# Last mixer tiles: T of tile 15 in its own buffer, y of tiles 11 to 15 over SyncE, output in four transfers

### What is the reference?

```python
h = jnp.concatenate([meta, x], axis=1)                      # 272 x 2048
hn = rms_norm(h, norm_mix)
u = (hn @ w_in).reshape(b, t, 128, 16)
# per group: state space scan with 64 complex states, y = C x + D u
z = jax.nn.gelu(y.reshape(b, t, 2048))
vg = z @ w_glu                                              # 2048 x 4096
h = h + vg[..., :2048] * jax.nn.sigmoid(vg[..., 2048:])
# top-1 of 4 groups, top-2 of its 8 experts, gated MLP 2048 -> 512 -> 2048
for e in range(32):
    hid = jax.nn.silu(xt @ w_gate[e]) * (xt @ w_up[e])
    out = out + gates[:, e:e + 1] * (hid @ w_down[e])
h = rms_norm(h + out, norm_final)[:, 16:]
```

### What was edited?

T of tile 15 gets a buffer t_last, cleared like the other two; its fetch no longer waits for y_product of tile 13. For tiles 11 to 15 y is sent and fetched by SyncE at the end of the turn of its loop with the same m, through one DRAM buffer for each tile, and SyncE waits for each send to land before it issues the fetch. GpSimd keeps tiles 0 to 10. The output goes out as four transfers of 128 partitions x 1024 columns, where it was eight of 32 partitions x 2048 columns.

```diff
--- before.py
+++ after.py
@@ -60,6 +60,7 @@
 UNIT = 4096
 EPS = 1e-6
 ROUND = 12582912.0
+Y_SP = 11
 TWO_PI = 6.2831845
 INV_2PI = 1.0 / (2.0 * math.pi)
 EXP_FLOOR = -32.0
@@ -146,6 +147,7 @@
         small = [y_sb[i // 8].rearrange("p g c -> p (g c)")[:, NS * (i % 4):NS * (i % 4) + NS] if i % 8 < 4
                  else s5b(NS) for i in range(16)]
         gain_rows = s5b(P)
+        t_last = s5b(GT, P)
         rs_u = s5b(T)
 
         nat = carver(REG3, CONST)
@@ -265,7 +267,7 @@
 
 
         u_dram = [nc.dram_tensor(f"u_dram{i}", (P, T), F32).ap() for i in range(2)]
-        y_dram = [nc.dram_tensor(f"y_dram{i}", (P, N), F32).ap() for i in range(2)]
+        y_dram = [nc.dram_tensor(f"y_dram{i}", (P, N), F32).ap() for i in range(2 + KT - Y_SP)]
         k_dram = [nc.dram_tensor(f"k_dram{i}", (H, GT, L * H), F32).ap() for i in range(2)]
         x_steps = a["x"].rearrange("b (c s) d -> (b s) c d", s=L)
         w_in = a["s5_w_in"].rearrange("a (k p) (n w) -> p (a n) k w", p=P, w=256)
@@ -295,6 +297,9 @@
 
         def flat(v):
             return v.rearrange("p g c -> p (g c)")
+
+        def t_of(m, j):
+            return t_last if isinstance(m, int) and m == KT - 1 else t_sb[j % 2]
 
         def z_of(m):
             return zT[:, bass.ds(m, 1), :].rearrange("p a t -> p (a t)")
@@ -341,19 +346,19 @@
                                  u_dram[j % 2].rearrange("(g h) (s c) -> s h g c", g=GT, s=L)[s]
                                  ).then_inc(s_uch, 16)
 
-            def y_send(m, j, done):
+            def y_send(m, j):
 
 
                 sp.wait_ge(s_yev, m + 1)
-                need(sp, s_ych, (m - 1) * (16 * GT))
-                sp.dma_start(y_dram[j % 2], flat(y_sb[j % 2])).then_inc(done, 16)
-
-            def y_fetch(m, j, done):
-
+                sp.dma_start(y_dram[2 + m - Y_SP], flat(y_sb[j % 2])).then_inc(s_ylout, 16)
+
+            def y_fetch(m, j):
+
+                sp.wait_ge(s_ylout, (m - Y_SP + 1) * 16)
                 for g in range(GT):
                     sp.dma_start(z_of(m)[H * g:H * g + H].rearrange("h (t c) -> h t c", t=L),
-                                 y_dram[j % 2].rearrange("(t h) (g c) -> g h t c", t=L, g=GT)[g]
-                                 ).then_inc(done, 16)
+                                 y_dram[2 + m - Y_SP].rearrange("(t h) (g c) -> g h t c", t=L, g=GT)[g]
+                                 ).then_inc(s_ylast, 16)
 
             def k_send(m, j):
 
@@ -381,13 +386,12 @@
                     k_send(m + 2, j + 2)
                 if m + 3 < KT:
                     u_fetch(m + 3, j + 3)
-
-            y_send(KT - 1, KT - 1, s_ylout)
-            sp.wait_ge(s_ylout, 16)
-            y_fetch(KT - 1, KT - 1, s_ylast)
-
-            sp.wait_ge(s_ych, (KT - 1) * (16 * GT))
-            sp.wait_ge(s_ylast, 16 * GT)
+                if m >= Y_SP:
+                    y_send(m, j)
+                    y_fetch(m, j)
+
+            sp.wait_ge(s_ych, Y_SP * (16 * GT))
+            sp.wait_ge(s_ylast, (KT - Y_SP) * (16 * GT))
             for i in range(2):
                 sp.dma_start(in_slot(2 + i), w_glu[:, 1 + 8 * i]).then_inc(ring[2 + i], 16)
 
@@ -448,13 +452,12 @@
                              ).then_inc(s_gf, 16)
 
             def store(also):
-                for s in range(L):
-                    t, r0 = s // 4, (s % 4) * CR
-                    sp.wait_ge(s_o, t + 1)
-                    if also:
-                        sp.wait_ge(s_oa, t + 1)
-                    sp.dma_start(out_steps[s], f_out[r0:r0 + CR, t, :]).then_inc(s_out, 16)
-                sp.wait_ge(s_out, 16 * L)
+                half = slice(0, D // 2), slice(D // 2, D)
+                for t in range(NT):
+                    for h, ready in ((0, s_oa if also else s_o), (1, s_o)):
+                        sp.wait_ge(ready, t + 1)
+                        sp.dma_start(out_steps[4 * t:4 * t + 4, :, half[h]], f_out[:, t, half[h]]).then_inc(s_out, 16)
+                sp.wait_ge(s_out, 16 * 2 * NT)
 
             expert_pass(0)
             sp.wait_ge(s_count, 1)
@@ -515,15 +518,18 @@
             pool.wait_ge(s_bct, 16)
             for i in range(2):
                 pool.memset(t_sb[i], 0.0).then_inc(s_tz, 1)
+            pool.memset(t_last, 0.0).then_inc(s_tz, 1)
 
             def t_fetch(m, j):
 
-                pool.wait_ge(s_tz, 2)
+                pool.wait_ge(s_tz, 3)
                 need(pool, s_tin, m * (16 * L))
                 pool.wait_ge(s_kout, (m + 1) * (16 * 4))
-                need(pool, s_y, m - 1)
+                if m < KT - 1:
+                    need(pool, s_y, m - 1)
+                into = t_of(m, j)
                 for q in range(L):
-                    pool.dma_start(t_sb[j % 2][H * q:H * q + H, :, P - H * (q + 1):P],
+                    pool.dma_start(into[H * q:H * q + H, :, P - H * (q + 1):P],
                                    k_dram[j % 2][:, :, 0:H * (q + 1)]).then_inc(s_tin, 16)
 
             def y_send(m, j):
@@ -542,13 +548,10 @@
 
             for m in range(KT):
                 t_fetch(m, m)
-                if m >= 3:
+                if 3 <= m < Y_SP + 3:
                     y_fetch(m - 3, m - 3)
-                if m >= 2:
+                if 2 <= m < Y_SP + 2:
                     y_send(m - 2, m - 2)
-            y_fetch(KT - 3, KT - 3)
-            y_send(KT - 2, KT - 2)
-            y_fetch(KT - 2, KT - 2)
 
 
             def residuals(it):
@@ -608,7 +611,10 @@
             def y_copy(m, j):
 
                 act.wait_ge(s_yt, m + 1)
-                need(act, s_yout, (m - 1) * 16)
+                if isinstance(m, int) and m - 2 >= Y_SP:
+                    act.wait_ge(s_ylout, (m - 1 - Y_SP) * 16)
+                else:
+                    need(act, s_yout, (m - 1) * 16)
                 act.activation(y_sb[j % 2].rearrange("p (i b) c -> p b i c", b=2),
                                bank[7][:, 2 * P:4 * P].rearrange("p (b i c) -> p b i c", b=2, i=4),
                                ACT.Copy).then_inc(s_yev, 1)
@@ -687,9 +693,9 @@
 
             def gelu(i):
 
-                act.wait_ge(s_ych, min(4 * i + 4, KT - 1) * (16 * GT))
-                if i == 3:
-                    act.wait_ge(s_ylast, 16 * GT)
+                act.wait_ge(s_ych, min(4 * i + 4, Y_SP) * (16 * GT))
+                if 4 * i + 4 > Y_SP:
+                    act.wait_ge(s_ylast, (4 * i + 4 - Y_SP) * (16 * GT))
                 act.activation(zT[:, 4 * i:4 * i + 4, :], zT[:, 4 * i:4 * i + 4, :], ACT.Gelu_apprx_tanh
                                ).then_inc(s_gelu, 1)
 
@@ -929,7 +935,7 @@
 
                 pe.wait_ge(s_tin, (m + 1) * (16 * L))
                 need(pe, s_yev, m)
-                by_chunk(u_ch[j % 4], lambda g: t_sb[j % 2][:, g], True)
+                by_chunk(u_ch[j % 4], lambda g: t_of(m, j)[:, g], True)
                 pe.wait_ge(s_xp, m + 1)
                 by_chunk(x_prev, lambda g: w_sb[j % 4][:, g].rearrange("p t h -> p (t h)"), False).then_inc(s_y, 1)
 
```

### Where does the old version spend its time?

How to read it: one execution, slowest core, us unless ns; L and a number is a source line. 1 busy time by engine, 2 the same in 40 slices (tenths; PEclk the granted TensorE clock), 3 DMA queues, 4 the chain that set the end, 5 groups by cost and what they waited for, 6 DMA issues and landing times.

```text
span 1478.5 us, 20358 instructions
## 1 busy us (share of the span) xinstructions
PE 1399.5 (95%) x8089; PEld 850.5 (58%) x8089; DVE 429.7 (29%) x804; ACT 251.7 (17%) x567; POOL 160.5 (11%) x307
## 2 busy tenths in 40 slices
PE   4999999799999999999999999999999999999995
PEld 2788888588888844544544544445445444453442
DVE  5789998101010311211211211112112111121013
ACT  4545556200000100000000000000000000000013
POOL 2137776400000000000000000000000000000000
PEclk9999999799999999999999999999999999999998
DMA  8156666469345278999999999999999999999993
GB/s 234 21 136 167 158 166 176 135 196 387 115 133 208 114 303 343 424 424 428 425 425 428 423 429 425 426 429 425 426 429 423 429 426 424 429 424 424 414 424 106
DMA packets 120551, 476.07 MB, mean 322 GB/s; under 512 B 29600, under 2 KB 84736, under 8 KB 87072
## 3 DMA queue, kind: packets, MB, share of 16 engines
q1 hardware_dynamic: 93888, 447.38, 75.2%
q10 hardware_dynamic: 17472, 17.93, 4.0%
q0 software_dynamic: 9136, 10.03, 3.3%
HBM read 467.81 MB, written 7.47 MB: 321 GB/s over the span
## 4 chain that ended last, share of the span: by engine, by line
PE 59%; DMA 27%; DVE 7%; issue 3%; POOL 1%; ACT 1%; SPq 1%; DVEq 0%; POOLq 0%; ACTq 0%
DMA arena<-in_moe_w_down 25%; PE bank L1140 19%; PE bank L1166 14%; PE bank L1053 13%; PE bank L849 3%; PE bank L1096 2%; PE bank L1111 2%; DMA arena<-in_meta_tokens 1%; PE bank L1219 1%; PE bank L840 1%; DVE arena L1445 1%; DVE arena L1452 1%; DVE arena L1443 1%; PE bank L966 1%; DVE arena L1438 1%
## 5 line engine op out<-in xcount | busy, mean ns | idle before, releaser
L1140 PE MATMUL bank<-arena 128*64 128x512 f32 x2048 | 447.7, 595 | 4.6 <-issue 3.0
L1140 PEld LDWEIGHTS bank<-arena 128*64 128x64 f32 x2048 | 148.9, 137 | 288.2 <-issue 286.2
L1166 PE MATMUL bank<-arena 128*64 128x512 f32 x960 | 209.3, 594 | 17.2 <-DMA arena<-in_moe_w_down 17.1
L1670 DVE TENSOR_TENSOR arena<-arena,bank 128x512 f32<-128x512 f32 x120 | 82.6, 688 | 444.4 <-PE bank L1111 444.4
L1053 PE MATMUL bank<-arena 128*128 128x256 f32 x896 | 196.8, 380 | 0.0
L1053 PEld LDWEIGHTS bank<-arena 128*128 128x128 f32 x896 | 169.2, 190 | 22.4
L849 PE MATMUL bank<-arena 128*128 128x272 f32 x512 | 151.1, 420 | 3.2 <-issue 3.2
L1166 PEld LDWEIGHTS bank<-arena 128*64 128x64 f32 x960 | 70.3, 137 | 145.7 <-issue 145.4
L1096 PE MATMUL bank<-arena 128*128 128x128 f32 x1024 | 119.7, 275 | 0.0
L1096 PEld LDWEIGHTS bank<-arena 128*128 128x128 f32 x1024 | 116.9, 192 | 0.8 <-issue 0.8
L1111 PE MATMUL bank<-arena 128*128 128x256 f32 x480 | 115.9, 392 | 0.0
(11 more groups left out here) (198 smaller groups left out, 909.8 us busy)
## 6 DMA issues: line engine op xcount, KB each, us to landing
arena<-in_moe_w_gate SPq DMA_DIRECT2D x64, 2048.0 KB, 18.9
arena<-in_moe_w_up SPq DMA_DIRECT2D x64, 2048.0 KB, 23.4
arena<-in_moe_w_down SPq DMA_DIRECT2D x64, 2048.0 KB, 26.0
arena<-in_s_w_glu SPq DMA_DIRECT2D x14, 2048.0 KB, 13.1
arena<-in_s_w_in ACTq DMA_DIRECT2D x6, 2048.0 KB, 10.5
arena<-in_s_w_in SPq DMA_DIRECT2D x2, 2048.0 KB, 11.2
arena<-in_s_w_glu ACTq DMA_DIRECT2D x2, 2048.0 KB, 11.4
u_dram<-arena SPq DMA_DIRECT2D x16, 136.0 KB, 2.0
```

The lines of the kernel that those rows point to most:

```text
L1140: last = pe.matmul(bank[j % 2][SL * i:SL * i + SL, :], xg[:, KT // 2 * half + k, SL * (j % 2):SL * (j % 2) + SL], gu_slot((2 * g + i) % 8) ...
L1166: last = pe.matmul(bank[4 + c % 2][SL * i:SL * i + SL, :], hid[i][:, f, :], dn_slot(u % 8)[:, f % 2, 512 * c:512 * c + 512], start=(f == 0 ...
L1670: dve.tensor_tensor(two_k, two_k, bank[6 + k % 2][:, :], ADD).then_inc(s_acc, 1)
```

### How fast was the old version?

| | us |
|---|---|
| time, median of 3 | 1476.82 (1476.80 to 1478.25) |
| the profiled execution's own time | 1480.23 |
| its span, first to last instruction | 1478.5 |
| TensorE busy (matmul) | 1399.5 |
| VectorE busy | 429.7 |
| mean granted TensorE clock, share of full | 0.989 |

### What did the forecast say?

The prediction took the close of the mixer and the final store as the two places that can set the end: 1476.8 us less 3 for the mixer and 2 for the store gives 1471.8 us, range 1467.5 to 1476.

### What happened to the run time?

Slower: a run takes 1.2% more time than it did.

The kernel takes 1494.38 us (median of 4, 1492.88 to 1496.29) against 1477.13 us before (1476.80 to 1478.25). The ratio is 1.0116, 95% interval 1.0099 to 1.0134: about 17 us slower.

A forecast was written before the change was run, and what follows sets the result against it.

The forecast's parts named there:

- The step that failed: Store at the kernel's end: four issues with 128 partitions in each transfer take 6 us, where 270 GB/s gives 7.8 us.
- The estimate: Store at the kernel's end: four issues of 128 partitions instead of eight issues save 2 us.
- The mixer: Close of the mixer: y leaves GpSimd's order, only y of tile 15 remains behind the last T fetch; gain 3 us.
- the last T fetch: GpSimd at the close of the mixer: the fetch for tile 15 starts at 260 to 264 us, as before.
- a delay of k by some 8 us: SyncE's order in the mixer: k of tile 15 is issued some 8 us late, behind y of tile 12.
- The T fetch of tile 14: Mixer, SyncE's order: k of tile 14, behind y of tile 11, lands some 1.5 us late.
- The last Gelu: Close of the mixer: it comes at about 281 us, 3 us earlier than 283.77.
- the next GLU weights: Behind the mixer: issued after the last y, they hold back most of any shrinking of the 10.19 us of GLU matmuls.
- The way to the slower side: SyncE's waits push T of tile 15 back 8 us or more, mixer ends 5 us later: 1480 us; slower had chance 0.10.

### Why was the prediction wrong?

It forecast 1471.8 us, 5 us less than before; measured was 1494.38 us.

**The main cause: the new store uses 4 of 16 DMA engines.** The step that failed is the one that gave the store 6 us instead of the 7.8 worked out from its rate, because each transfer has 128 partitions. It looked at the number of partitions, which is the SBUF side, only. On the DRAM side a transfer is a block of 4 steps x 32 rows x 1024 columns, with 4 as its outermost dimension. The store took 25.8 us instead of 10.3 from the first issue to the end, at a DMA share of 0.25 and 102 GB/s, with 4 small packets for each transfer where it was 16, and the store change alone made the kernel 15 us slower (1493.58 us against 1478.71 us, ratio 1.0103). With the store as four transfers of two steps each, an outermost dimension of 2, the share was 0.13, the rate 54 GB/s and the store 44.5 us; with four transfers to 128 rows in a line, an outermost dimension of 128, they were 1.00, 401 GB/s and 7.0 us. The store before had 32 on both sides and a share of 0.99 in one window and 0.98 on average.

The Trainium skill, "DMA: Bandwidth & Descriptors", section "Why a DMA increments its semaphore by 16 and not by 1", states the rule: the descriptor generator takes the slowest dimension over 1 of each side and runs on the largest number of engines up to 16 that divides both. By that rule the eight stores of 32 rows run on 16 engines, the four stores of the change on 4 and the stores of two steps on 2; the shares 0.99, 0.25 and 0.13 of this case agree, and so does 1.00 with 128 on both sides.

**With all engines at work, four transfers of 128 partitions were faster, but it isn't shown that the partitions are the reason.** The estimate was 2 us less for the store. With 128 rows in a line on both sides the store took 7.0 us instead of 10.3, and the kernel 3.5 us less than before (ratio 0.9976). That kernel writes the rows of the output in another order, its DRAM rows are closer together (8 KB for 64 KB) and its pieces are 4 KB for 8 KB, so how much of the 3.3 us belongs to the 128 partitions alone stays open. The distance of 64 KB and the 8 KB pieces don't make an engine slow by themselves: in the store of two steps each, with both, two engines moved 54 GB/s, 27 each, while in the store before 16 engines moved 253 GB/s, 16 each.

**The mixer: 3 us were forecast, 1.2 to 1.6 us came, and by another way.** The prediction said that the last T fetch (GpSimd reads k of tile 15 back from DRAM as T) would start at 260 to 264 us, as before. It started at 263.54 us, inside that range but not as before: counted from y_product of tile 12, TensorE's step that needs T, it starts 4.4 us later (263.54 - 235.62 = 27.9 us, before 260.27 - 236.74 = 23.5 us). The reason is that k of tile 15 waits in SyncE's order behind y of tiles 11 and 12 and behind u of tile 15, and GpSimd stood idle for 7.8 us until it had landed. The cost was in the prediction as a delay of k by some 8 us, and k did go out at 259.03 instead of 251.63, 8.5 us later when counted from y_product of tile 12; what was wrong was that the work taken from GpSimd would make up for all of it. The T fetch of tile 14 came 3.0 us later, where 1.5 us were estimated, and didn't set the end. The last Gelu started at 281.36 us, where about 281 was forecast, but counted in the same way that is 1.3 us earlier (45.7 us for 47.0) and not 3, and it no longer sets the end: TensorE is still in its GLU matmuls when it is done. The prediction also said that the next GLU weights would hold back what TensorE wins with its clock. They did not: TensorE runs from y_product of tile 15 straight into the GLU tiles. The 80 GLU matmuls behind that y_product took 24.7 us and now take 18.4 us: a wait of 3.9 us in their midst is gone, and the 32 behind it take 228 instead of 318 ns each, at a granted clock of 1.00 where it was 0.50 from 285 to 290 us. That is more than the delay of y_product of tile 15 (34.1 us behind that of tile 12, before 29.5), and the difference is the gain. With the mixer part alone, the store as before, the kernel took 1477.82 us against 1478.71 us (ratio 0.9995, interval 0.9986 to 1.0005), so the runs can't tell this gain from nothing.

**The way to the slower side that the prediction named was not the one that came.** It was SyncE's waits pushing T of tile 15 back by 8 us and the mixer's end by 5. The T fetch was pushed back by 4.4 us (4.6 with the mixer part alone), and the mixer still ended 1.2 to 1.6 us earlier.

**A remainder.** By the medians the store alone costs 14.9 us and the mixer part alone gains 0.9, together 14.0 us, and the whole change cost 17. The intervals, 12.9 to 17.7 us for the store alone and 14.6 to 19.8 for the whole change, overlap, so the runs don't show that anything is missing. In the profiled execution of the change, the slowest of its four, TensorE lost 3.3 us between the first GLU tile behind the mixer and the last matmuls (1164.1 us, in the kernel before 1160.8, with the mixer part alone 1160.6, with the store alone 1160.9). The router matmuls took 10.38 us there:

```profile
497.69 10.38 PE bank L972 x76
```

and in the kernel before

```profile
500.40 8.75 PE bank L966 x76
```

at a granted clock of 0.78 (495 to 500 us) and 0.88 (500 to 505 us), before 1.00 in both. A second place is 64 expert matmuls (line 1146 after, from 1341.8 us) that took 16.89 us, before 15.53, with a granted clock of 0.73 from 1345 to 1350 us, before 0.93. Neither of the kernels that have only one of the two parts shows these losses (8.75 us in both; 15.65 us with the mixer part alone, 15.29 us with the store alone). The other three executions of the change had a mean granted clock of 0.984 or 0.985 and this one 0.981, which points to the one execution; it isn't settled.

### What carries over to other kernels?

Before a transfer is merged or split, write down the outermost dimension of both sides as the transfer has them, and not the number of partitions alone: here 4 on the DRAM side left 12 of 16 DMA engines idle and cost 15 us at the very end, where nothing hides it, and 2 left 14 idle, while 32 or 128 on both sides kept all busy. The DMA share in a window that holds only this transfer shows it at once, as a flat 0.25 or 0.13. And where an issuing engine works in order, a send that must land before its fetch is issued delays everything queued behind it, so count what stands behind it and not only what leaves the other engine's queue.

### What was not expected of the hardware?

While SyncE was still issuing the four transfers, the four DMA engines moved only 41 to 66 GB/s, in the windows of 1 us from 1470 to 1475 us, at shares of 0.19 to 0.30; the last issue began at 1472.0 us and took 4.1 us, and from 1475 to 1485 us the rate was 102 GB/s. The store took about 5 us longer than its 2.1 MB at 102 GB/s (20.6 us). By the windows about 2.4 us of that come from the low rate up to 1475 us, 1.3 us lie between the first issue and 1470 us, and the rest at the end, where the rate falls to 62 GB/s from 1490 us on. An issue took 0.5 to 4.1 us there, up to 7.3 us with two engines at work, and 0.35 to 1.2 us with 16. Why the rate is low during the issues was not examined.

With all engines busy, the eight stores of 32 partitions moved 270 GB/s in a window with a share of 0.99 and the four of 128 partitions to rows in a line 401 GB/s at 1.00: a share near 1 doesn't say that the rate is the best to be had.
